# Larger expert groups late in a mixture of experts, and weight tiles moved to ScalarE's DMA queue

**Profile.** The page is one execution under the profiler, slowest core; times in us unless marked ns, Lnnn a source line. Parts: engine busy times, 40 slices in busy tenths (PEclk is TensorE's granted clock), DMA queues, the critical chain, the costliest instruction groups (busy, mean ns, idle before and its releaser), DMA issues.

```text
span 837.4 us, 13566 instructions
## 1 busy us (share of the span) xinstructions
PE 810.7 (97%) x5526; PEld 490.3 (59%) x5526; DVE 414.2 (49%) x1043; ACT 173.8 (21%) x337; POOL 30.7 (4%) x89
## 2 busy tenths in 40 slices
PE   9999999999999999999999889999999999999995
PEld 7657777777667767767453443553554455355462
DVE  6377899864549676327643404412431441342503
ACT  3342011336421331014110111110111111011113
POOL 0000301600010000000000000000000000000000
PEclk9999999999999999999999999999999999999999
DMA  7323254232533502999999999999999999999994
GB/s 297 102 79 103 77 170 151 78 137 100 184 114 105 179 27 66 367 424 423 419 421 409 426 427 425 427 427 429 425 428 429 427 427 426 427 428 428 419 412 183
DMA packets 31776, 248.10 MB, mean 296 GB/s; under 512 B 3648, under 2 KB 4928, under 8 KB 18272
## 3 DMA queue, kind: packets, MB, share of 16 engines
q1 hardware_dynamic: 31568, 246.68, 72.9%
q10 hardware_dynamic: 144, 0.52, 0.2%
HBM read 242.27 MB, written 4.92 MB: 295 GB/s over the span
## 4 chain that ended last, share of the span: by engine, by line
PE 81%; DMA 8%; DVE 7%; ACT 2%; issue 1%; DVEq 0%; SPq 0%
PE psum L1252 29%; PE psum L662 13%; PE psum L1188 5%; PE psum L1301 5%; PE psum L673 5%; DMA sb_arena<-w_gu 4%; PE psum L1135 4%; DMA sb_spare<-w_gu 3%; PE psum L1106 2%; DVE sb_arena L1905 1%; DVE sb_arena L1902 1%; PE psum L1333 1%; PE psum L986 1%; PE psum L1182 1%; PE psum L1277 1%
## 5 line engine op out<-in xcount | busy, mean ns | idle before, releaser
L1252 PE MATMUL psum<-sb_arena 128*64 128x512 f32 (+1 forms) x1184 | 238.6, 593 | 3.4 <-DMA sb_arena<-w_gu 2.9
L1252 PEld LDWEIGHTS psum<-sb_arena 128*64 128x64 f32 (+1 forms) x1184 | 76.4, 130 | 150.9 <-issue 142.4
L662 PE MATMUL psum<-sb_arena 128*128 128x313 f32 (+2 forms) x480 | 127.2, 423 | 0.1
L2380 DVE TENSOR_TENSOR sb_arena<-sb_arena,psum 128x512 f32<-128x512 f32 x14 | 9.6, 688 | 204.2 <-PE psum L1252 204.2
L662 PEld LDWEIGHTS psum<-sb_arena 128*128 128x128 f32 x480 | 90.2, 190 | 34.5 <-issue 2.3
L2364 DVE TENSOR_TENSOR sb_arena<-sb_arena,psum 128x288 f32<-128x288 f32 x104 | 46.4, 454 | 60.2 <-PE psum L1301 57.8
L673 PE MATMUL psum<-sb_arena 128*128 128x288 f32 x256 | 67.6, 414 | 0.0
L1252 PE MATMUL psum<-sb_constant,sb_arena 128*64 128x512 f32 (+1 forms) x144 | 63.6, 593 | 4.0 <-DMA sb_spare<-w_gu 3.2
L1252 PE MATMUL psum<-sb_spare,sb_arena 128*64 128x512 f32 (+1 forms) x144 | 63.5, 594 | 0.0
L673 PEld LDWEIGHTS psum<-sb_arena 128*128 128x128 f32 x256 | 46.8, 190 | 17.7 <-issue 5.7
L2373 DVE STREAM_TRANSPOSE sb_arena<-sb_arena 32x64 f32<-32x64 f32 (+1 forms) x224 | 54.9, 245 | 2.9
(11 more groups left out here) (430 smaller groups left out, 876.0 us busy)
## 6 DMA issues: line engine op xcount, KB each, us to landing
sb_arena<-w_gu SPq DMA_DIRECT2D x44, 2048.0 KB, 34.6
sb_arena<-w_dn SPq DMA_DIRECT2D x18, 2048.0 KB, 35.5
sb_arena<-w_gu SPq DMA_DIRECT2D x16, 1024.0 KB, 20.8
sb_arena<-w_in SPq DMA_DIRECT2D x30, 512.0 KB, 3.5
sb_constant<-w_gu SPq DMA_DIRECT2D x6, 2048.0 KB, 30.3
sb_spare<-w_gu SPq DMA_DIRECT2D x6, 2048.0 KB, 34.8
sb_arena<-w_dn SPq DMA_DIRECT2D x20, 512.0 KB, 12.8
sb_arena<-w_gab SPq DMA_DIRECT2D x16, 512.0 KB, 3.6
```

Of the source, the lines that this page charges most:

```text
L662: last = mm(bk(n % 2, N)[:, first_col(n):], w_ring[n % 2][:, k, :], (xw if n < 2 else xnT)[:, k, first_col(n):], start=(k == 0), stop=(k = ...
L1252: last = mm(bank[b][own_, :], rows[:, k, own_], weights(s, k), start=(k == 0), stop=(k == of - 1))
```

**Starting point.**

- median of three runs: 840.41 us (840.17 to 840.49)
- span of the profiled execution: 837.4 us
- TensorE (PE) busy: 810.7 us, 97%
- VectorE (DVE), ScalarE (ACT) busy: 414.2 us, 173.8 us
- DMA: 248.10 MB, mean 296 GB/s
- granted TensorE clock: 9 of 10 or more in all slices
- chain that ended last, by engine: PE 81%, DMA 8%, DVE 7%, ACT 2%

**Reference program.**

```python
merged = sigmoid(gA) * (yA @ p['w_oA']) + sigmoid(gB) * (yB @ p['w_oB'])
h = h + merged @ p['w_o']
xt = rmsnorm(h)
gidx = top_k(softmax(xt @ router_g + b_g), 1)            # one of 4 groups
ev, eidx = top_k(expert logits of that group, 2)         # 2 of its 8 experts
for each expert e:
    hid = silu(xt @ wg[e]) * (xt @ wu[e])
    y += gate[:, e] * (hid @ wd[e])
y = rmsnorm(h + y)
```

**Change tried.** Three things. The groups behind the first three are six of two experts and three of four instead of ten of two and one of four (12 groups instead of 14). The flag also rises when more than twelve of the ranked experts have over 32 tokens, for which VectorE runs three more instructions. The last six tiles of `w_oB` and the last two of `w_o` are loaded through ScalarE's queue, at the places where ScalarE's program has them, and SyncE goes on to the expert weights without waiting for the products that free those tiles. Two of the expert loads change places.

```diff
+OWN_OA = KD + 2
+WIDE = 12
...
-        SIZES = (2, 2, 4, *[2] * 10, 4)
+        SIZES = (2, 2, 4, *[2] * 6, 4, 4, 4)
...
-        FIRST_RANK = (0, 2, 24, *range(4, 24, 2), 28)
+        FIRST_RANK = (0, 2, 24, *range(4, 4 + WIDE, 2), 16, 20, 28)
...
             def load_oa(first, end):
                 for i in range(first, end):
-                    if i >= KD + 3:
-                        sp.wait_ge(S["ob_mm"], i - KD - 2)
-                    elif i >= 3:
+                    if i >= 3:
                         sp.wait_ge(S["oa_mm"], i - 2)
...
-            load_oa(4, 2 * KD)
+            load_oa(4, OWN_OA)
             sp.wait_ge(S["ch_y_sb"], 2 * NC)
             load_part(0, 0, (0,))
...
             load_part(0, 1, (0,))
-            for j in (6, 7):
-                sp.wait_ge(S["proj_done"], WO_T + j - 5)
-                sp.dma_start(w_ring[j % 2], dram["w_o"][j]).then_inc(S[f"ld_w{j % 2}"], 16)
             load_part(0, 1, (1,), 1)
...
             load_part(0, 2, (0,))
+            sp.wait_ge(S["op_merge"], 2 * KD)
+            load_part(1, 1, (2,))
             sp.wait_ge(S["proj_done"], WO_T + 6)
             load_part(0, 2, (1,), 1)
-            sp.wait_ge(S["op_merge"], 2 * KD)
-            load_part(1, 1, (2,))
...
             A(srow[:, 0:QM], bk(2, QM), ACT.Sqrt, bias=K("eps"), scale=1.0 / P).then_inc(S["head_root"], 1)
+            for i in range(OWN_OA, 2 * KD):
+                if i < KD + 3:
+                    act.wait_ge(S["oa_mm"], i - 2)
+                else:
+                    act.wait_ge(S["ob_mm"], i - KD - 2)
+                act.dma_start(oa_ring[i % 3], dram["w_oab"][i % KD][:, i // KD]).then_inc(S[f"ld_oa{i % 3}"], 16)
...
                 A(h_sq[:, j, :], hT[:, j, :], ACT.Square).then_inc(S["rms_sq"], 1)
+                if j < 2:
+                    act.wait_ge(S["proj_done"], WO_T + j + 1)
+                    act.dma_start(w_ring[j % 2], dram["w_o"][j + 6]).then_inc(S[f"ld_w{j % 2}"], 16)
...
+            TS(key[:, 4:E], taken[:, 0, 4:E], B32 + 0.5, None, ALU.is_gt)
             step(V.tensor_reduce(flag_f, taken[:, 0, :], AX.X, ALU.max))
+            step(V.tensor_reduce(gm[:, 0:1], key[:, 4:E], AX.X, ALU.add))
+            step(STT(flag_f, gm[:, 0:1], CAP / (WIDE + 0.5), flag_f, ALU.mult, ALU.max))
             TS(flag, flag_f, CAP + 0.5, None, ALU.is_gt).then_inc(S["flag"], 1)
```

**After the run.** Slower: a run takes 2.9% more time than it did.

The changed kernel takes 863.93 us (median of five runs, 862.56 to 866.88) against 840.41 us before. By the medians that is 23.5 us more; the ratio estimated over all runs is 1.0291, with a 95% interval of 1.0273 to 1.0308. The forecast was 838.5 us, with a range of 834 to 843.

The account below looks back on a forecast made before the run. The prediction took DMA to bound the expert stage. From 840.4 us it took 1.4 for the end and 2 for the earlier start, and added 1.5 for slower w_oB landings: 838.5 us, range 834 to 843.

Parts of the forecast that it names:

- 1.5 us for the collision: In the w_oB products: tiles landing slower beside 2 MB expert loads stall TensorE ahead of the first gate product, adding 1.5 us.
- The counter-case: At the w_oB products: tiles landing after 7 us or more delay TensorE about 6 us, 843 us; slower by over 0.2%: 0.22.
- the 3.9 us of lead: In the w_oB products: each tile is asked for two products ahead, 3.9 us at 1.94 us per product.
- 2 us from the earlier start: Expert loads starting near 319 instead of 336.13 us save about 2 us, after part of about 4 us is lost again.
- 1.4 us at the end: After the last weights land, TensorE, no longer behind thanks to two groups fewer, may give back about 1.4 us.
- The expert stage is bound by DMA: In the expert stage from about 350 us on, DMA sets the pace, at 409 to 429 GB/s without a gap.
- a group of four costs TensorE no more than a pair: In the expert stage: 20.97 us of matmuls in a stretch with four experts' gate and up, against 20.80 for two.
- The three more VectorE instructions cost nothing: On VectorE: the three small added instructions run beside the gather and cost nothing.

**Why the prediction was wrong.**

The main cause: six 256 KB tiles of w_oB weights, moved to ScalarE's queue, took 9.6 to 15.8 us to land beside 2 MB expert loads on SyncE's queue, instead of 2.7. The eight w_oB products took 38.44 us instead of 15.52, and everything behind them came 22.85 us later. With only the loads moved the kernel took 865.47 us, with only the groups enlarged 840.34 us, and with both, but SyncE's expert loads held until the last tile had nearly landed, 840.85 us, against 840.41 us before.

**The step that failed: 1.5 us for the collision.** The forecast named the collision of the tiles with the expert loads as the term against the change, sized it at 1.5 us by a guess, and gave 843 us as the strongest way to the other side, with a landing of 7 us or more. The mechanism was right, and the size was off by fifteen times: 22.9 us. The guess left out three things.

First, the DMA engines take rows from the two queues in turn, one for one: in 2 us of the kernel changed they passed 48 rows of 2 KB of the tiles and 47 rows of 16 KB of the expert loads, and the counts stayed even with shorter rows. So a tile's 8 rows per engine (128 rows over 16 engines) go by in 5.5 us instead of 1.3. With the rows of the early expert loads cut from 16 KB to 4 and 2 KB, single tiles passed in 2.1 and 1.4 us, and the kernel took about 851 us. Second, with a backlog on the other queue a tile's first packet came 3.4 to 3.7 us after its issue, alone 1.0; why is open. Third, tiles stand in line in ScalarE's queue, and a ring of three with requests tied to products turns late landings into a chain: the tiles for products 3 to 5 were asked for at 323 to 330 us, those for products 6 to 8 only when the former were used, at 338 to 344. So a landing is paid twice, 12.09 and 15.78 us. The counter-case had the chain, but too short a landing. Two landings of 7 us, less twice the 3.9 us of lead, give its 6 us; with 12.09 and 15.78 the same sum gives 20.1, and slower products and small gaps are the other 2.8.

The company was mostly expert loads, but for the first three tiles also a 2 MB store of the same row length; how much of their delay is the store's was not measured. A deeper ring was not tried either.

The Trainium skill, page "DMA: Bandwidth & Descriptors", section "Issuing engines are not separate DMA queues", says that transfers started by different engines run on the same 16 DMA engines and interleave, and that a second issuing engine saves only the issue time. The trace agrees: ScalarE issues in 0.33 us, and the median landing grew from 2.7 to 11.6. Its section "Queues, rings and completion order" says that an engine takes turns between queues packet by packet. The trace agrees, with the 48 against 47 packets above, each of them one row here.

**2 us from the earlier start: none.** The expert loads were to start earlier and get ahead. The forecast had 1.7 MB outstanding at the first gate product and gave back half for a queue that runs dry. Outstanding were about 2.5 MB, and the gain from them was lost whole. With the tiles out of the way and the expert loads started at 323 us the kernel took 840.69 us, a ratio of 1.0007 (0.9990 to 1.0024). The ten homes (the 2 MB places for expert weights) were full before the first gate product freed one, so the queue fell to 103 GB/s for 5 us. In that time the kernel before moved old bytes at 428 GB/s, just as new homes came free, and 35 us behind the first gate product it had only 0.3 MB more left to move. A later start, by which 2 MB less was moved ahead of the first gate product, 4.7 us of transfer, took 843.62 us (ratio 1.0053), about 4 to 5 us more, so the kernel before had no slack on that side.

**1.4 us at the end: none.** TensorE was expected to be behind there, and to catch up with fewer groups. It was not behind where it counts: the second half of the last up product started 414.8 us behind the first gate product before, with no wait, less than 0.1 us after its weights had landed; after the change it waited 1.8 us for them and started at 415.1. From there the same chain of 32 us runs in both. Taking 2.2 us of warming matmuls (that nothing reads) out of it did not shorten the time (ratio 1.0012, 1.0001 to 1.0023); in the profiled run an up product ahead of them, slowed by the clock, took it all back, so this run doesn't settle what that chain is worth.

**What held.** The expert stage is bound by DMA, and a group of four costs TensorE no more than a pair: the larger groups alone raised TensorE's waits for expert weights from 6 to 50 us and left the time where it was, 840.34 us, at a ratio of 1.0002. The three more VectorE instructions cost nothing that could be seen.

**The clock.** It fell to 0.50 in the waits for w_oB, and a product took up to 4.18 us instead of 1.94. This reads like a cost of 7.6 us (23.1 us busy instead of 15.5). With TensorE kept busy through the waits by matmuls that nothing reads, the eight products took 37.4 us instead of 38.4, so in that stage the clock cost about 1 us. The kernel took 863.08 us, a ratio of 1.0253 (1.0231 to 1.0275), which leaves the clock about 3 us by the ratios, with intervals that just touch.

**What to carry to other kernels.**

A small load that an engine needs soon must not be in flight beside a backlog of large transfers, on whichever queue it is issued: either all of it is issued ahead of the backlog, with a place to land, or the backlog waits for it. What it costs can be estimated from the rows: here each row of the small load waited for one row of the other queue, and a load that stands in line in its own queue waits for the one ahead as well. One tile issued at the same moment as the backlog was enough for 10 us. Before starting a prefetch earlier, count its homes: once they are full ahead of the first use, more lead buys nothing, and the stage behind it is set by when homes come free and by the bytes still to come.

**What was not expected of the hardware.**

- A 256 KB load landed in 2.7 us alone on ScalarE's queue, and in 9.6 to 15.8 us beside 2 MB transfers on SyncE's, though it is a small load. The two queues went row by row: 48 rows of 2 KB and 47 of 16 KB in 2 us.
- With a backlog on the other queue its first packet came 3.4 to 3.7 us after the issue instead of 1.0, with rows of 2, 4 and 16 KB alike.
- Interleaved 2 KB rows slow the large loads too: 387 to 390 GB/s from 340 to 360 us, and 404 to 410 GB/s with 4 KB rows from 335 us on, against 420 to 434 with whole rows of 16 KB.
- In the kernel changed, waits of up to 11.3 us in the large groups took the granted clock to 0.83, 0.83 and 0.66 in three stretches (680 to 720, 720 to 760 and 760 to 780 us), with no effect on the time, as DMA set the pace there: from the first gate product to the end it took 447.3 us against 446.85. In another run a wait of 3.34 us, with a clock of 0.53 behind it, made half an up product take 6.54 instead of 3.65 us on the last chain.
